# Weights in host-made 1 MB blocks, and x and mem already transposed, for a two-layer encoder with experts

## The edit

The host lays every unit out as one block of 128 partitions x 8 KB, so a partition's part of a unit is contiguous in memory: `w` holds the dense units, `we` those of the experts, in the order of use. x and mem are given a second time as `xt` and `memt`, transposed, with the width on the partitions; the kernel splits them from SBUF and no longer transposes them. x in rows is still loaded, later, for the residual. Units 0 and 1 come in five pieces, with mem's four pairs of chunks between them, and the first panel goes through mem's chunks with both token tiles at each. The identity is loaded later.

```diff
+        PIECES = [(0, 0, 1), (0, 1, 2), (0, 2, 4), (1, 0, 2), (1, 2, 4)]
+        def piece(buf, k):
+            u, c0, c1 = PIECES[k]
+            return buf[:, u, c0 * PW:c1 * PW]
...
         @block.sync
         def _(sp):
-            sp.dma_start(IDN[:, :], t["c_ident"]).then_inc(idn_in, 16)
-            for u, src in enumerate(dense_units):
-                if u == 1:
-                    for tt in range(TT):
-                        sp.dma_start(MEMX[:, tt, :], t["mem"][0].rearrange("(p t) d -> p t d", t=TT)[:, tt, :]
-                                     ).then_inc(mem_in[tt], 16)
-                elif u == 2:
+            def mem_pair(k):
+                sp.dma_start(MTF[:, 2 * k:2 * k + 2, :], t["memt"][:, 2 * k:2 * k + 2, :]).then_inc(mem_in[k], 16)
+
+            def weight_piece(k):
+                u, c0, c1 = PIECES[k]
+                sp.dma_start(piece(RAW, k), W[u, :, c0 * PW:c1 * PW]).then_inc(piece_sem(k), 16)
+
+            mem_pair(0)
+            weight_piece(0)
+            weight_piece(1)
+            mem_pair(1)
+            weight_piece(2)
+            mem_pair(2)
+            weight_piece(3)
+            mem_pair(3)
+            weight_piece(4)
+            for u in range(2, U_MOE):
+                if u == 4:
+                    sp.dma_start(XTF[:, :, :], t["xt"]).then_inc(xt_in, 16)
+                    sp.dma_start(IDN[:, :], t["c_ident"]).then_inc(idn_in, 16)
+                if u == R:
                     sp.dma_start(X[:, :, :], t["x"][0].rearrange("(p t) d -> p t d", t=TT)).then_inc(x_in, 16)
                 if u >= R:
                     sp.wait_ge(lo_done, u - R + 1)
-                c = src.shape[1]
-                sp.dma_start(RAW[:, u % R].rearrange("p (c n) -> p c n", c=c), src).then_inc(raw_in[u % R], 16)
+                sp.dma_start(RAW[:, u % R], W[u]).then_inc(raw_in[u % R], 16)
...
-                sp.dma_start(RAW[:, s].rearrange("p (c n) -> p c n", c=c),
-                             expert_unit(kind, e, p, h)).then_inc(raw_in[s], 16)
+                sp.dma_start(RAW[:, s], WE[e, i]).then_inc(raw_in[s], 16)
...
+            def mem_hi(k):
+                act.wait_ge(mem_in[k], 16)
+                nc.scalar.activation(MTH[:, 2 * k:2 * k + 2, :], MTF[:, 2 * k:2 * k + 2, :], ACT.Copy
+                                     ).then_inc(mth_done, 1)
+            def piece_hi_of(k):
+                act.wait_ge(piece_sem(k), 16)
+                nc.scalar.activation(piece(HI, k), piece(RAW, k), ACT.Copy
+                                     ).then_inc(hi_done if k in (2, 4) else piece_hi, 1)
...
-            pe.wait_ge(idn_in, 16)
-            for tt in range(TT):
-                pe.wait_ge(mem_in[tt], 16)
-                for k in range(2):
-                    fill(F_MEM + 2 * tt + k, [MEMX[:, tt, (4 * k + i) * P:(4 * k + i + 1) * P] for i in range(4)])
...
                 if n == 0:
-                    pe.wait_ge(lo_done, 1)
-                    for tt in range(TT):
-                        pe.wait_ge(tp_free, F_MEM + 2 * tt + 1)
...
+                    for c in range(KC):
+                        h, i = divmod(c, 4)
+                        cols = slice(i * PW, (i + 1) * PW)
+                        if c % 2 == 0:
+                            pe.wait_ge(mtl_done, c // 2 + 1)
+                        if c in arrived:
+                            pe.wait_ge(*arrived[c])
+                        for tt in range(TT):
+                            tok = slice(tt * P, (tt + 1) * P)
+                            last = three(PS[:, tt], MTH[:, c, tok], MTL[:, c, tok], HI[:, h, cols],
+                                         LOD[:, h, cols], c == 0, c == KC - 1)
...
-                if n == 0:
-                    pe.wait_ge(x_in, 16)
-                    fills(F_X, X)
...
+    def block(w):
+        c = w.shape[0] // p
+        return np.ascontiguousarray(w.reshape(c, p, w.shape[1]).transpose(1, 0, 2)).reshape(p, -1)
```

More of the change, by code:

```diff
@@ L22, in hybrid_encoder @@
     KC = D // P
-    NM = t["mem"].shape[1]
+    NM = t["memt"].shape[2]
     HD = D // 8
@@ L27, in hybrid_encoder @@
     AW = NS * HD
-    FF = t["a_ffn_gate"].shape[2]
-    NE, FE = t["b_moe_gate"].shape[1], t["b_moe_gate"].shape[3]
+    FF = t["w_cols"]["a_ffn_gate"]
+    NE, FE = t["we"].shape[0], t["w_cols"]["b_moe_gate"]
     PW = 512
@@ L40, in hybrid_encoder @@
     PANEL = KC * PW // UNIT
-    PROJ = t["a_w_in"].shape[2] // PW
+    PROJ = t["w_cols"]["a_w_in"] // PW
     U_MEM_A = 0
@@ L99, in hybrid_encoder @@
         XTL = at("XTL", [P, KC, S], f32r, REST0 + 16384)
+        XTF = at("XTF", [P, KC, S], f32, REST0 + 16384)
         MIXH = at("MIXH", [P, KC, S], f32r, REST0 + 8192)
@@ L102, in hybrid_encoder @@
         M0 = REST0 + 24576
-        MEMX = at("MEMX", [P, TT, D], f32, EXT)
         MTH = at("MTH", [P, KC, S], f32r, M0)
         MTL = at("MTL", [P, KC, S], f32r, M0 + 8192)
+        MTF = at("MTF", [P, KC, S], f32, M0 + 8192)
         PR = at("PR", [P, 2, TT, PW], f32, M0)
@@ L175, in hybrid_encoder @@
         used = sem("used")
-        mem_in = [sem("mem_in0"), sem("mem_in1")]
+        mem_in = [sem(f"mem_in{k}") for k in range(KC // 2)]
+        piece_in = [sem(f"piece_in{k}") for k in range(5)]
+        mth_done, mtl_done = sem("mth_done"), sem("mtl_done")
+        piece_hi, piece_lo = sem("piece_hi"), sem("piece_lo")
+        xt_in, xth_done, xtl_done = sem("xt_in"), sem("xth_done"), sem("xtl_done")
         x_in, idn_in, mask_in = sem("x_in"), sem("idn_in"), sem("mask_in")
@@ L220, in hybrid_encoder, with piece_sem @@
         block = ctx.enter_context(nc.Block())
[L223 to L262, removed]
+        W, WE = t["w"], t["we"]
+        assert W.shape[0] == U_MOE and WE.shape[1] == EXP_U
+        PIECES = [(0, 0, 1), (0, 1, 2), (0, 2, 4), (1, 0, 2), (1, 2, 4)]
+        def piece(buf, k):
+            u, c0, c1 = PIECES[k]
+            return buf[:, u, c0 * PW:c1 * PW]
+        def piece_sem(k):
+            return {2: raw_in[0], 4: raw_in[1]}.get(k, piece_in[k])
         def slot_of(o):
@@ L277, in lo_slot @@
             return LOD[:, s] if s < RD else LOE[:, s - RD]
-        F_MEM, F_X = 0, 4
-        F_K = 8
+        F_K = 0
         F_X1 = F_K + 2 * 9
@@ L286, in hybrid_encoder @@
         F_X3 = F_QB + 2
-        TH = {F_MEM: 0, F_X: 4, F_X1: 8, F_H: 12, F_X2: 12 + 2 * (FULL + 1), F_X3: 16 + 2 * (FULL + 1)}
+        TH = {F_X1: 0, F_H: 4, F_X2: 4 + 2 * (FULL + 1), F_X3: 8 + 2 * (FULL + 1)}
         def fbank(f):
@@ L371, in _, with load, panel @@
                     sp.wait_ge(lo_done, u - R + 1)
-                c = src.shape[1]
-                sp.dma_start(RAW[:, u % R].rearrange("p (c n) -> p c n", c=c), src).then_inc(raw_in[u % R], 16)
-            def load(ub, kind, e, p, h, o):
+                sp.dma_start(RAW[:, u % R], W[u]).then_inc(raw_in[u % R], 16)
+            def load(ub, e, i, o):
                 sp.wait_ge(lo_done, ub + (o - R + 1))
                 s, _turn = slot_of(o)
-                c = 2 if kind == "down" else 4
-                sp.dma_start(RAW[:, s].rearrange("p (c n) -> p c n", c=c),
-                             expert_unit(kind, e, p, h)).then_inc(raw_in[s], 16)
+                sp.dma_start(RAW[:, s], WE[e, i]).then_inc(raw_in[s], 16)
             def early(h):
-                src = expert_unit("down", EARLY_E, STEPS - 1, h)
-                sp.dma_start(EARLY[h][:, :].rearrange("p (c n) -> p c n", c=2), src).then_inc(early_in[h], 16)
+                sp.dma_start(EARLY[h][:, :], WE[EARLY_E, EARLY_U + h]).then_inc(early_in[h], 16)
             def expert(q, e, starts_stream=False, tail_early=False):
                 ub = q * PASS_U + e * EXP_U + U_MOE
[L389 to L395, removed]
+                for i in range(4):
+                    load(ub, e, i, i)
+                def panel(i0, up, early_buffers=False):
+                    for i in range(4, 9):
+                        load(up, e, i0 + i, i)
                     if early_buffers:
@@ L398, in panel @@
                         early(0)
-                    load(up, "down", e, prev, 1, 9)
+                    load(up, e, i0 + 9, 9)
                     if early_buffers:
@@ L405, in expert @@
                 if starts_stream:
-                    panel(1, 0, ub, True)
+                    panel(0, ub, True)
                     first = 2
                 with sp.Fori(first, STEPS) as p:
-                    panel(p, p - 1, ub + (p - 1) * STEP_U)
+                    panel((p - 1) * STEP_U, ub + (p - 1) * STEP_U)
                 if not tail_early:
-                    for i, (kind, h) in enumerate(DOWN):
-                        load(ub, kind, e, STEPS - 1, h, EARLY_U + i)
+                    for i in range(EARLY_U, EXP_U):
+                        load(ub, e, i, i)
             expert(0, 0, starts_stream=True)
@@ L515, in hi_first @@
                 nc.scalar.activation(HI[:, split_slot(o)], RAW[:, s], ACT.Copy).then_inc(hi_done, 1)
-            hi(0)
-            hi_fills(F_MEM, MTH)
```

(111 more changed lines are left out.)

## The program it belongs to

```python
for i in range(DEPTH):                       # DEPTH = 2
    if i % 2 == 0:
        y = _dilated_mixer(x, mem, a_w_in, a_w_mem_kv, a_w_out)   # x @ w_in, mem @ w_mem_kv, ... @ w_out
        x = _layer_norm(ALPHA * x + y, a_ln1_g, a_ln1_b)
        y = _swiglu(x, a_ffn_gate, a_ffn_up, a_ffn_down)          # d_ff 2816
        x = _layer_norm(ALPHA * x + y, a_ln2_g, a_ln2_b)
    else:
        y = _fourier_mixer(x, mem, b_w_in, b_fourier_g, b_w_mem_kv, b_w_out)
        x = _layer_norm(ALPHA * x + y, b_ln1_g, b_ln1_b)
        y = _moe_swiglu(x, b_router_w, b_router_b, b_moe_gate, b_moe_up, b_moe_down)  # 8 experts of 3584
        x = _layer_norm(ALPHA * x + y, b_ln2_g, b_ln2_b)
```

## The kernel as it stood

| what | value |
|---|---|
| time, median of 3 runs | 1533.28 us (1531.02 to 1534.33) |
| span of the profiled execution | 1531.5 us |
| PE busy | 1483.2 us (97%) |
| DVE busy | 1192.2 us (78%) |
| ACT busy | 911.5 us (60%) |
| moved by DMA | 438.55 MB, mean 286 GB/s |
| DMA packets | 188135, of them 187968 under 8 KB |

### Its profile

One profiled execution on the slowest core, in us unless ns is written; L12 is line 12 of the kernel. 1 busy time (PEld: TensorE's weight loads), 2 busy tenths in 40 slices (PEclk: granted clock), 3 DMA queues, 4 the chain that ended last, 5 costly groups with the idle time before them and its releaser, 6 DMA issues.

```text
span 1531.5 us, 18914 instructions
## 1 busy us (share of the span) xinstructions
PE 1483.2 (97%) x6920; PEld 1226.8 (80%) x6920; DVE 1192.2 (78%) x938; ACT 911.5 (60%) x730; POOL 8.6 (1%) x19
## 2 busy tenths in 40 slices
PE   7999989999999799999999999999999999999997
PEld 6888767888877688888888888888888888888885
DVE  4444657555486789799899889989879989988995
ACT  5443544444335466677586767766667758676772
POOL 0000010000000000000000000000000000000000
PEclk9999999999999899999999999999999999999999
DMA  9654425554544589899889989989989998998992
GB/s 356 208 192 166 137 95 187 193 180 177 192 141 160 191 304 375 312 360 383 326 297 383 377 309 377 378 311 361 384 319 361 381 376 300 379 383 306 379 381 77
DMA packets 188135, 438.55 MB, mean 286 GB/s; under 512 B 6928, under 2 KB 9104, under 8 KB 187968
## 3 DMA queue, kind: packets, MB, share of 16 engines
q1 hardware_dynamic: 186640, 433.15, 77.6%
q0 software_dynamic: 1456, 4.85, 1.0%
HBM read 436.93 MB, written 1.05 MB: 286 GB/s over the span
## 4 chain that ended last, share of the span: by engine, by line
PE 90%; DVE 6%; ACT 2%; issue 1%; DMA 0%; SPq 0%; ACTq 0%
PE PS L1175 27%; PE PS L1177 27%; PE PS L1176 27%; PE PS L1461 2%; PE PS L1504 2%; PE PS L1189 2%; DVE LOE L1044 1%; ACT HI L637 1%; DVE X L841 1%; DVE SM L828 1%; DVE LOD L747 1%; DVE X L845 1%; ACT PR L490 0%; DMA MEMX<-in_mem 0%; PE PS L1405 0%
## 5 line engine op out<-in xcount | busy, mean ns | idle before, releaser
L637 ACT ACTIVATE HI<-RAW 128x2048 fp32r<-128x2048 f32 x328 | 599.8, 1917 | 3.0 <-PE PS L1177 2.2
L1044 DVE TENSOR_TENSOR LOD<-RAW,HI 128x2048 fp32r<-128x2048 f32 x163 | 368.0, 2285 | 36.0 <-ACT HI L637 36.0
L1044 DVE TENSOR_TENSOR LOE<-RAW,HI 128x2048 fp32r<-128x2048 f32 x165 | 369.2, 2284 | 11.4 <-ACT HI L637 11.4
L1175 PE MATMUL PS<-HI,XEH 128*128 128x512 f32 x896 | 354.3, 395 | 0.3
L1177 PE MATMUL PS<-HI,XEL 128*128 128x512 f32 x896 | 349.5, 390 | 0.0
L747 DVE TENSOR_TENSOR LOD<-RAW,HI 128x2048 fp32r<-128x2048 f32 x73 | 167.2, 2291 | 174.0 <-ACT HI L465 174.0
L465 ACT ACTIVATE HI<-RAW 128x2048 fp32r<-128x2048 f32 x73 | 139.7, 1914 | 200.8 <-PE PS L1177 192.6
L1175 PEld LDWEIGHTS PS<-HI,XEH 128*128 128x128 f32 x896 | 168.4, 188 | 36.5 <-DVE LOE L1044 3.3
L667 ACT ACTIVATE EHTH<-PS 128x512 fp32r<-128x512 f32 x56 | 33.5, 598 | 275.1 <-PE PS L1504 275.1
L1177 PEld LDWEIGHTS PS<-HI,XEL 128*128 128x128 f32 x896 | 168.1, 188 | 35.9
L1176 PE MATMUL PS<-LOE,XEH 128*128 128x512 f32 x480 | 187.1, 390 | 0.0
(11 more groups left out here) (206 smaller groups left out, 1588.3 us busy)
## 6 DMA issues: line engine op xcount, KB each, us to landing
RAW<-in_b_moe_gate SPq DMA_DIRECT2D x112, 1024.0 KB, 6.2
RAW<-in_b_moe_up SPq DMA_DIRECT2D x112, 1024.0 KB, 7.1
RAW<-in_b_moe_down SPq DMA_DIRECT2D x110, 1024.0 KB, 6.0
RAW<-in_a_w_in SPq DMA_DIRECT2D x20, 1024.0 KB, 5.0
RAW<-in_a_ffn_gate SPq DMA_DIRECT2D x11, 1024.0 KB, 5.0
RAW<-in_a_ffn_up SPq DMA_DIRECT2D x11, 1024.0 KB, 5.0
RAW<-in_a_ffn_down SPq DMA_DIRECT2D x11, 1024.0 KB, 4.7
RAW<-in_a_w_mem_kv SPq DMA_DIRECT2D x4, 1024.0 KB, 12.0
```

The source lines that it names most:

```text
L637: nc.scalar.activation(HI[:, split_slot(o)], RAW[:, s], ACT.Copy).then_inc(hi_done, 1)
L1044: nc.vector.tensor_tensor(lo_slot(split_slot(o)), RAW[:, s], HI[:, split_slot(o)].bitcast(f32), ALU.subtract).then_inc(lo_done, 1)
L1175: nc.tensor.matmul(out, xh, wh, start=first, stop=False)
```

## On the chip

About level: a run takes 0.36% less time than it did.

The changed kernel takes 1528.16 us, median of 4 runs (1527.27 to 1529.0), against 1533.51 for the kernel before, median of 4 (1531.02 to 1534.33). The ratio is 0.9964, 95% interval 0.9952 to 0.9976: faster by 5.35 us, where 8.7 had been summed up; 1528.16 lies inside the predicted range of 1,518 to 1,529, 0.8 us from its upper end. The profiled executions have spans of 1531.5 and 1526.7 us.

The account below looks back on a forecast made before the run. The prediction took TensorE to bound the kernel almost everywhere, with only the start open. Gains of 6.1 (start) and 3.65 (transposes of x) less 1.0 (late data) made 8.7 us: 1,524.5 us, range 1,518 to 1,529.

Parts of the forecast that it names:

- Where the gain lies: Whole kernel: TensorE bounds it almost everywhere, so a better weight layout can only pay where TensorE waits, at the start.
- The layout of the weights: Expert stage: should not move, as transfers already keep up; longer packets give back a microsecond or two at most.
- The feared slowdown by packets of 8 KB: Expert stage: 8 KB packets stream 3% slower over 900 us, 18 us lost, about 1,551 us; slower by over 0.2%: 0.05.
- The start, 6.1 us earlier: Kernel start: first projection matmul at about 6.1 us instead of 12.18, needing less data first; 6.1 us gained.
- full flow: First transfers: about 0.39 MB per us from about 3.4 us on, so 0.52 MB are there at about 4.8 us.
- The transposes of x, 3.65 us: TensorE's otherwise gapless stretch: the sixteen transposes of x go, priced at the rate of mem's; 3.65 us gained.
- The stretched panel, 1.0 us: First panel, 10.9 us: starts while its 3.1 MB still land; third piece and next unit about 1 us late; 1.0 lost.

## Looking back

### Why the prediction was right in direction and too large in size

The main cause of the gain is the splitting of the first two units and of mem into pieces: TensorE starts its first projection matmul at 6.60 us instead of 12.18. With the pieces undone alone, and the block layout and the host's transposes kept, the kernel took 1533.8 us, ratio 1.0003 to the kernel before: the whole 5.35 us was gone. In the traces of before and after, the lead at the second panel of 512 columns is 4.64 us: 2.98 from the start (5.58 earlier, less 2.60 of a longer first panel) and 1.66 from x's transposes, which are no longer done. Pieces with mem and x still transposed on TensorE were not run, so what the pieces would bring without the host's transposes is not shown.

The forecast was faster, about 1,524.5 us within 1,518 to 1,529, and 1528.16 lies just inside. The sum of 8.7 us was 3.35 too large; its three terms all missed to the same side, so no two errors cancelled, and it was the width of the range that held the time.

- **Where the gain lies: right.** The prediction had TensorE as the bound nearly everywhere and only the start as open. The lead was 4.64 us at the second panel, 4.7 at the first matmul on x and 5.0 at the last matmul on the experts' input. The expert stage itself took 974.5 us before and 974.6 after.
- **The layout of the weights: right.** It was said not to move the expert stage. With the order of before inside the blocks put back alone, so that the transfers gather rows of 2 and 4 KB again, the kernel took 1528.84 us, the same within the intervals; the DMA share from 800 to 1,100 us was 0.98 instead of 0.93, and TensorE was as busy (299.90 of 300 us). The feared slowdown by packets of 8 KB did not come. That rival took the experts' need as about 380 GB/s; the row of before has 359 there.
- **The start, 6.1 us earlier: nearly right.** It was 5.58: the first projection matmul came at 6.60 us instead of the 6.1 that was worked out. The sum had the transfers in full flow, 0.39 MB per us, from 3.4 us on. That step failed: between 4 and 8 us the changed kernel moved 249 GB/s, and over 400 only from 8 us on. It hardly touched the first piece, but it held back the later ones (below).
- **The transposes of x, 3.65 us: mis-sized, the largest miss.** The price was taken from mem's sixteen transposes, 3.65 us in the row of before. The same sixteen on x held TensorE for 1.66 us, and sixteen put back into the changed kernel for 1.67 us (time 1529.76 us, ratio 0.9986 with 0.9977 to 0.9996; the trace, not the time, tells 1.67 from 3.65). The term was 2.0 us too large. Of this 1.64 us is pace: mem's were the first work of TensorE, and from their first start to the next matmul passed 3.30 us (8.88 to 12.18). The other 0.35 us is the overlap with that matmul, which a row's duration includes.
- **The stretched panel, 1.0 us: mis-sized, by 1.6 us.** The term stood for data that arrive late in the first panel. That panel lost 2.60 us against before, as two things lie over each other there. TensorE's first twelve matmuls start 0.43 us apart and not 0.227, which the sum did not have. And the low half of the third piece of weights (512 KB) is done at 12.34 us, about 3 us after a TensorE at full pace would need it (6.60 + 12 x 0.227 = 9.3), where the sum had 1 us. The small transfers flow more slowly: with the pieces undone the rate between 4 and 8 us was 422 GB/s instead of 249. With twelve matmuls on a constant tile ahead of the panel TensorE ran it at full pace, and waited 2.45 us for that piece; the time stayed at 1528.04 us. With most of the loads of the panel left out the second panel started 1.89 us earlier (half pace then lasted for six matmuls), and with both 2.90 us (1526.09 us). With rows of 2 KB in the blocks the third piece was there 1.2 us sooner, and the second panel started only 0.25 us earlier, as the half pace lasted until 12.20 us.
- **Why removing the transposes pays so little by itself.** Before, TensorE spent most of its time at half pace on mem's transposes, when it had little else to do, and only three projection matmuls followed at that pace. In the changed kernel the projection matmuls themselves go at half pace. With the pieces undone and neither mem nor x transposed, 1.66 us of x's transposes were gone, the panel was 1.31 us longer (nine matmuls at half pace) and the first matmul came 0.36 us later: the second panel started at 25.43 us, before at 25.42.

The profile lists a granted clock of 1.00 from 0 to 10 and from 10 to 20 us of the changed kernel, while the step of a 512-column matmul goes from 0.43 to 0.227 us. Taken at one column per cycle (512 / 0.427 and 512 / 0.227) the first is the pace of 1.2 GHz and the second, 2.26, is near that of 2.4. The Trainium skill ("TensorE: Matmul & The Clock Gate", the section "Wait — 56ns, not 53.3ns?") gives 426.7 ns from start to start for 512 columns while the array is cold, and 215.7 once it is warm. The trace agrees with the first, and has 227 for the second, with a weight load for every matmul.

The Trainium skill ("DMA: Bandwidth & Descriptors", the section "Measured (HBM→SBUF, 128 partitions, SWDGE, issued from GpSimd)") advises transfers of 1 MiB or more, from a table of transfers issued from GpSimd. The traces, with transfers issued from SyncE, agree on the rate, at the start too: 422 GB/s between 4 and 8 us with whole units of 1 MB, 249 with pieces and pairs of 256 and 512 KB. The small ones paid all the same, because the first matmul needs 0.5 MB and not 2: it came at 6.60 us instead of 12.54.

The two larger misses have one thing in common: a duration was taken without asking at what pace the engine ran. Half pace was priced for x's transposes, where TensorE was at full pace, and full pace for the first panel, where it began at half. The three misses (2.0, 1.6 and 0.5) take 8.7 us down to the lead of 4.6 at the second panel. The traces end 4.8 us apart and the medians 5.35; the last 0.6 us is not explained, and it is within the scatter of single executions.

### What to carry to other kernels

At the start of a kernel that TensorE bounds, the first transfers, their splits and the first matmuls are a chain: cut the first units small, and check with whole ones whether it is the pieces or the layout that pays. Small pieces have a price of their own: here they flowed at 249 GB/s where whole units flowed at 422, and the later ones came late. A layout that only unburdens the DMA engines gained nothing here, where TensorE hardly waits for them. Take a price from rows in which the engine ran at the pace it will have where the price is applied, and where two limits lie over each other, test them together as well: at the start of the second panel, work ahead of the first gave nothing alone, early data gave 1.89 us, and both gave 2.90.

### What the runs showed of the hardware

- The half pace at the start of TensorE's work lasted for different times: in the changed kernel twelve matmuls of 512 columns (6.60 to about 12 us), six with early data (6.52 to 9.21), nine with whole units (12.54 to 16.51), twelve with rows of 2 KB (6.94 to 12.20), and before three, behind sixteen transposes (8.88 to 13.53). Sixteen transposes held TensorE for 3.30 us in it and for 1.66 out of it (3.65 and 1.91 us in their rows, overlap with the next matmul included). The granted clock in the table does not show it: it is 1.00 throughout.
- While the first transfers came in, from 4 to 8 us, the rate depended on their size and layout: 249 GB/s with pieces of 256 and 512 KB cut out of blocks with 8 KB per partition, 347 with the same pieces of blocks with rows of 2 KB, 422 with whole units of 1 MB. The third piece's high half began at 10.02 us in the first case and at 8.78 in the second. Why was not tried. From 10 to 20 us, with 1 MB transfers, the order is the other way: 425 GB/s with 8 KB per partition, 396 with rows of 2 KB.
- In the middle of the kernel the lead rose and fell in two stretches in which the granted clock of the two profiled executions differed: 440 to 450 us stood at 0.83 before, 435 to 455 us at 1.00 after; 500 to 530 us at 0.77 before, 495 to 525 at 0.66 after. The lead went from 4.7 to 6.2 us (last matmul on x, 456.9 and 450.7) and back to 5.1 (first on XEH, 527.3 and 522.2). That the clock alone did this is not shown.
